# Hybrid decoder layer on eight cores: the feed-forward part as a pipeline over groups of 4, 4, 3, 3 and 3 tiles

### Which function is being tuned?

```python
def rms_norm(x, g):
    y = x * lax.rsqrt(jnp.mean(x * x, axis=-1, keepdims=True) + EPS)
    return y * g
...
def hybrid_layer(x, ...):                     # x: (rows, 1024)
    ...                                       # mixer: projection, GLA heads, S5 heads, output projection
    x = x + rms_norm(mix, g_post_mix)
    h = rms_norm(x, g_pre_ffn)
    f = (jax.nn.silu(h @ w_gate) * (h @ w_up)) @ w_down    # D_FF = 2816
    x = x + rms_norm(f, g_post_ffn)
```

### Which lines change?

Four things change, all behind the barrier. The gate and up weights are loaded in four column slices each and the down weight in two row halves, every one with a buffer name of its own; gate and half of down are issued on SyncE's queue, up and the other half on ScalarE's, and all stand behind the loads of the first two tiles and ahead of those of the third and fourth. The groups are 4, 4, 3, 3, 3 tiles (the sample tile is in the last one), h2T is doubled, and the norms and transposes of the next group are recorded among the gate and up slices of this one. The down product waits for actT slice by slice, and its two PSUM banks are read by one instruction of 1024 columns; its norm uses Ln and Exp as the other norm does. The second half of the norm before the transposes moves from ACT to DVE, and the eight copies out of the transposes become two, on DVE. The eight PSUM banks become views of one tensor, and three small constants are placed so that the feed-forward part may use the other mixer constants' room.

```diff
@@ -213,7 +213,8 @@
     NW = 53000
     arena_t = es.enter_context(nc.sbuf_tensor("arena", [128, NW], F32))
     AR = Arena(arena_t, NW)
-    banks = [es.enter_context(nc.psum_tensor("bank%d" % i, [128, 512], F32)) for i in range(8)]
+    psum_t = es.enter_context(nc.psum_tensor("bank", [128, 4096], F32))
+    banks = [psum_t[:, 512 * i:512 * i + 512] for i in range(8)]
     bank_bufs = [Buf("bank%d" % i) for i in range(8)]
     bank_rr = [0]
 
@@ -282,8 +283,11 @@
 
     MV = [0, 1, 2, 3, 4, 8, 12, 16, 20, 24, 28, 32]
     NM = len(MV)
+    identb = AR.alloc([128], BF16); b_identb = Buf("identb")
+    gpf_col = AR.alloc([8], F32)
+    eps_t = AR.alloc([1], F32); b_eps = Buf("eps")
+    FFN_MARK = AR.mark()
     identf = AR.alloc([128], F32); b_identf = Buf("identf")
-    identb = AR.alloc([128], BF16); b_identb = Buf("identb")
     onesb = AR.alloc([128], BF16); b_onesb = Buf("onesb")
     masks = {}
...
-    gpm_col = AR.alloc([8], F32); gpf_col = AR.alloc([8], F32); b_gcol = Buf("gcol")
+    gpm_col = AR.alloc([8], F32); b_gcol = Buf("gcol")
...
-    eps_t = AR.alloc([1], F32); b_eps = Buf("eps")
...
@@ -1004,98 +1007,149 @@
             dma("sp", s5imp, tB[0:16, 128:256], [b_tB], [], b_tB)
     S.barrier()
 
-    AR.reset(PERSIST_MARK)
+    AR.reset(FFN_MARK)
+    GMAX = 512
     gpf_row = AR.alloc([D], F32); b_gpf_row = Buf("gpf_row")
-    dma("sp", gpf_row, g_post_ffn.partition_broadcast(128), [], [b_gpf_row], b_gpf_row)
     wg = AR.alloc([8, DFF], BF16)
     wu = AR.alloc([8, DFF], BF16)
     wd = AR.alloc([NFF, D], BF16)
-    GT = 512
-    h2T = AR.alloc([8, GT], BF16); b_h2T = Buf("h2T")
-    actT = AR.alloc([NFF, GT], BF16); b_actT = Buf("actT")
-    x1r = [AR.alloc([D], F32) for _ in range(2)]; b_x1r = [Buf("x1r0"), Buf("x1r1")]
-    sgt = [AR.alloc([GT], F32) for _ in range(2)]; b_sgt = [Buf("sgt0"), Buf("sgt1")]
+    h2T = [AR.alloc([8, GMAX], BF16) for _ in range(2)]; b_h2T = [Buf("h2T0"), Buf("h2T1")]
+    actT = AR.alloc([NFF, GMAX], BF16); b_actT = [Buf("actT%d" % i) for i in range(NFF)]
+    NX = 3
+    x1r = [AR.alloc([D], F32) for _ in range(NX)]; b_x1r = [Buf("x1r%d" % i) for i in range(NX)]
+    sgt = [AR.alloc([GMAX], F32) for _ in range(2)]; b_sgt = [Buf("sgt0"), Buf("sgt1")]
     ot = [AR.alloc([D], F32) for _ in range(2)]; b_ot = [Buf("ot0"), Buf("ot1")]
     fhn = [AR.alloc([D], BF16) for _ in range(2)]; b_fhn = [Buf("fhn0"), Buf("fhn1")]
     fst = [AR.alloc([8], F32) for _ in range(2)]; b_fst = [Buf("fst0"), Buf("fst1")]
     fst2 = [AR.alloc([8], F32) for _ in range(2)]; b_fst2 = [Buf("fst20"), Buf("fst21")]
 
-    b_wgh = [Buf("wgh0"), Buf("wgh1")]
-    b_wuh = [Buf("wuh0"), Buf("wuh1")]
-    b_wdh = Buf("wdh")
+    FFC = [(0, 6), (6, 12), (12, 17), (17, 22)]
+    slice_of = {}
+    for si, (a_, e_) in enumerate(FFC):
+        for f_ in range(a_, e_):
+            slice_of[f_] = si
+    b_wgs = [Buf("wgs%d" % i) for i in range(4)]
+    b_wus = [Buf("wus%d" % i) for i in range(4)]
+    b_wds = [Buf("wds0"), Buf("wds1")]
+    wg_v = wg_b.rearrange("(k p) c -> p k c", p=128)
+    wu_v = wu_b.rearrange("(k p) c -> p k c", p=128)
+    wd_v = wd_b.rearrange("(k p) c -> p k c", p=128)
+
     def issue_ffn_weight_loads():
-        for hh in range(2):
-            cs_ = slice(hh * 1408, (hh + 1) * 1408)
-            for kt in range(8):
-                rs_ = slice(kt * 128, (kt + 1) * 128)
-                dma("sp", wg[:, kt, cs_], wg_b[rs_, cs_], [b_cvg], [b_wgh[hh]], b_wgh[hh])
-                dma("sp", wu[:, kt, cs_], wu_b[rs_, cs_], [b_cvu], [b_wuh[hh]], b_wuh[hh])
-        for kt in range(NFF):
-            dma("sp", wd[:, kt, :], wd_b[kt * 128:(kt + 1) * 128, :], [b_cvd], [b_wdh], b_wdh)
-
-
-    groups = [(g * GT, GT, yp, g * GT) for g in range(SEQ // GT)] + [(SEQ, 128, ys, 0)]
-    oi = 0
-    xi_ = 0
-    for (row0, ng, ydst, yrow0) in groups:
...
-        if row0 == 0:
-            issue_ffn_weight_loads()
+        for si, (a_, e_) in enumerate(FFC):
+            cs_ = slice(a_ * 128, e_ * 128)
+            dma("sp", wg[:, :, cs_], wg_v[:, :, cs_], [b_cvg], [b_wgs[si]], b_wgs[si])
+            dma("act", wu[:, :, cs_], wu_v[:, :, cs_], [b_cvu], [b_wus[si]], b_wus[si])
+        dma("sp", wd[:, 0:11, :], wd_v[:, 0:11, :], [b_cvd], [b_wds[0]], b_wds[0])
+        dma("act", wd[:, 11:22, :], wd_v[:, 11:22, :], [b_cvd], [b_wds[1]], b_wds[1])
+        dma("sp", gpf_row, g_post_ffn.partition_broadcast(128), [], [b_gpf_row], b_gpf_row)
+
+    tiles = [(t * 128, yp, t * 128) for t in range(SEQ // 128)] + [(SEQ, ys, 0)]
+    sizes = [4, 4, 3, 3, 3]
+    groups = []
+    for n_ in sizes:
+        groups.append(tiles[:n_]); tiles = tiles[n_:]
+    xi = [0]
+    pair_i = [0]
+    gu_i = [0]
+
+    def load_x1(row0):
+        k = xi[0] % NX
+        xi[0] += 1
+        dma("sp", x1r[k], x1d[row0:row0 + 128, :], [], [b_x1r[k]], b_x1r[k])
+        return x1r[k], b_x1r[k]
+
+    def next_pair():
+        k = 4 + 2 * (pair_i[0] % 2)
+        pair_i[0] += 1
+        return k
+
+    def rstd_of(s_, bs):
+        act(s_[:, 1:2], s_[:, 0:1], AF.Ln, [bs, b_eps], [bs], bias=eps_t, scale=1.0 / D)
+        act(s_[:, 2:3], s_[:, 1:2], AF.Exp, [bs], [bs], scale=-0.5)
+
+    ni = [0]
+
+    def norm_a(row0):
+        i = ni[0] % 2
+        ni[0] += 1
+        X1, bX1 = load_x1(row0)
+        H_, bH = fhn[i], b_fhn[i]
+        s_, bs = fst[i], b_fst[i]
+        act(H_, X1, AF.Square, [bX1], [bH, bs], accum=s_[:, 0:1])
+        rstd_of(s_, bs)
+        ts("dve", H_, X1, s_[:, 2:3], None, ALU.mult, None, [bX1, bs], [bH])
+        return H_, bH
+
+    def norm_b(H_, bH, hs, j):
+        k = next_pair()
+        for half in range(2):
+            bk, bb_ = banks[k + half], bank_bufs[k + half]
+            pe([(bk[:, q * 128:(q + 1) * 128], H_[:, (half * 4 + q) * 128:(half * 4 + q + 1) * 128], identb, True, True)
+                for q in range(4)], [bH, b_identb], [bb_])
+            tt("dve", h2T[hs][:, half * 4:half * 4 + 4, j * 128:(j + 1) * 128],
+               bk.rearrange("p (q t) -> p q t", q=4),
+               gpf_col[:, half * 4:half * 4 + 4].unsqueeze(2).to_broadcast([128, 4, 128]), ALU.mult,
+               [bb_, b_gcol], [b_h2T[hs]])
+
+    def gate_up(ff, hs, ng):
+        k = 2 * (gu_i[0] % 2)
+        gu_i[0] += 1
+        bkg, bbg, bku, bbu = banks[k], bank_bufs[k], banks[k + 1], bank_bufs[k + 1]
+        fs = slice(ff * 128, (ff + 1) * 128)
+        pe([(bkg[:, 0:ng], wg[:, kt, fs], h2T[hs][:, kt, 0:ng], kt == 0, kt == 7) for kt in range(8)],
+           [b_wgs[slice_of[ff]], b_h2T[hs]], [bbg])
+        pe([(bku[:, 0:ng], wu[:, kt, fs], h2T[hs][:, kt, 0:ng], kt == 0, kt == 7) for kt in range(8)],
+           [b_wus[slice_of[ff]], b_h2T[hs]], [bbu])
+        sgl, bsgl = sgt[ff % 2], b_sgt[ff % 2]
+        act(sgl[:, 0:ng], bkg[:, 0:ng], AF.Silu, [bbg], [bsgl])
+        tt("dve", actT[:, ff, 0:ng], sgl[:, 0:ng], bku[:, 0:ng], ALU.mult, [bsgl, bbu], [b_actT[ff]])
+
+    oi = [0]
+
+    def down(j, row0, ydst, yrow):
+        i = oi[0] % 2
+        oi[0] += 1
+        O, bO = ot[i], b_ot[i]
+        s_, bs = fst2[i], b_fst2[i]
+        X1, bX1 = load_x1(row0)
+        k = next_pair()
+        js = slice(j * 128, (j + 1) * 128)
+        for half in range(2):
+            bk, bb_ = banks[k + half], bank_bufs[k + half]
+            hs_ = slice(half * 512, (half + 1) * 512)
+            for (a_, e_) in ((0, 11), (11, 18), (18, NFF)):
+                pe([(bk, actT[:, ff, js], wd[:, ff, hs_], ff == 0, ff == NFF - 1) for ff in range(a_, e_)],
+                   [b_actT[ff] for ff in range(a_, e_)] + [b_wds[0 if e_ <= 11 else 1]], [bb_], skip=True)
+        PP = psum_t[:, 512 * k:512 * k + 1024]
+        pb = [bank_bufs[k], bank_bufs[k + 1]]
+        act(O, PP, AF.Square, pb, [bO, bs], accum=s_[:, 0:1])
+        rstd_of(s_, bs)
+        stt("dve", O, PP, s_[:, 2:3], gpf_row, ALU.mult, ALU.mult, pb + [bs, b_gpf_row], [bO])
+        tt("dve", O, O, X1, ALU.add, [bO, bX1], [bO])
+        dma("sp", ydst[yrow:yrow + 128, :], O, [bO], [], bO)
+
+    pend = [norm_a(t[0]) for t in groups[0][0:2]]
+    issue_ffn_weight_loads()
+    for j, t in enumerate(groups[0]):
+        H_, bH = pend[j]
+        norm_b(H_, bH, 0, j)
+        if j + 2 < len(groups[0]):
+            pend.append(norm_a(groups[0][j + 2][0]))
+    for gi, grp in enumerate(groups):
+        hs = gi % 2
+        ng = 128 * len(grp)
+        nxt = groups[gi + 1] if gi + 1 < len(groups) else []
+        held = {}
         for ff in range(NFF):
-            bkg, bbg = pbank()
-            pe([(bkg[:, 0:ng], wg[:, kt, ff * 128:(ff + 1) * 128], h2T[:, kt, 0:ng], kt == 0, kt == 7) for kt in range(8)],
-               [b_wgh[ff // 11], b_h2T], [bbg])
-            bku, bbu = pbank()
-            pe([(bku[:, 0:ng], wu[:, kt, ff * 128:(ff + 1) * 128], h2T[:, kt, 0:ng], kt == 0, kt == 7) for kt in range(8)],
-               [b_wuh[ff // 11], b_h2T], [bbu])
...
+            gate_up(ff, hs, ng)
+            if ff >= 2 and (ff - 2) % 4 == 0 and (ff - 2) // 4 < len(nxt):
```

(19 more changed lines are left out.)

### What does the profiler show before the change?

One profiled execution on the slowest core, in us unless ns is written; L12 is line 12 of the kernel. 1 busy time (PEld: TensorE's weight loads), 2 busy tenths in 40 slices (PEclk: granted clock), 3 DMA queues, 4 the chain that ended last, 5 costly groups with the idle time before them and its releaser, 6 DMA issues.

```text
span 2378.4 us, 26048 instructions; the slowest of 8 cores (2357.4 to 2378.4 us)
## 1 busy us (share of the span) xinstructions
PE 1289.6 (54%) x8808; PEld 784.2 (33%) x8808; DVE 785.2 (33%) x1667; ACT 677.0 (28%) x1296; POOL 52.7 (2%) x146
## 2 busy tenths in 40 slices
PE   0004545026555564655557465624297496793985
PEld 0004444024334342433435243312143242341434
DVE  0064201124536344453534436363122112122121
ACT  0210313124333252333424233222311312213112
POOL 0320001000000000000000000000000000000000
PEclk9999957556666776666667666757599698896997
DMA  0520894311010010101001010101542102002011
GB/s 17 168 65 0 102 129 75 70 34 36 1 54 1 17 37 0 54 1 53 1 4 51 0 54 1 36 1 35 179 129 85 53 1 97 10 18 89 1 54 37
DMA packets 42534, 110.03 MB, mean 46 GB/s; under 512 B 10121, under 2 KB 18674, under 8 KB 40450
## 3 DMA queue, kind: packets, MB, share of 16 engines
q1 hardware_dynamic: 38098, 90.80, 12.3%
q0 software_dynamic: 1472, 17.30, 5.8%
q10 hardware_dynamic: 2832, 0.26, 0.1%
HBM read 105.31 MB, written 37.63 MB: 60 GB/s over the span
## 4 chain that ended last, share of the span: by engine, by line
PE 46%; ACT 15%; DMA 15%; DVE 13%; issue 8%; SPq 1%; DVEq 1%; ACTq 0%; POOL 0%; POOLq 0%
PE bank L239 41%; DVE arena L254 7%; ACT arena L251 6%; PE bank L237 5%; ACT arena L266 4%; DMA arena<-wd_bf 2%; DVE arena L262 2%; ACT L251 2%; DMA arena<-sgla 2%; DMA arena<-wu_bf 2%; DMA arena<-xp 2%; DVE arena L258 2%; DMA arena<-w_in 1%; DMA arena<-x_scratch 1%; DMA arena<-s_c_re 1%
## 5 line engine op out<-in xcount | busy, mean ns | idle before, releaser
L239 PE MATMUL bank<-arena 128*128 128x512 bf16 (+13 forms) x7036 | 1148.7, 331 | 895.5 <-DVE arena L254 186.4
L239 PEld LDWEIGHTS bank<-arena 128*128 128x128 bf16 (+7 forms) x7036 | 690.5, 124 | 1345.2 <-issue 1038.6
L254 DVE TENSOR_TENSOR arena<-arena 128x256 f32<-128x256 f32 (+7 forms) x824 | 356.2, 436 | 361.3 <-ACT arena L251 262.7
L251 ACT ACTIVATE arena<-bank 128x512 f32<-128x512 f32 (+7 forms) x355 | 171.1, 487 | 586.3 <-PE bank L239 570.0
L237 PE MATMUL bank<-arena 128*64 128x64 bf16 (+6 forms) x1772 | 144.4, 273 | 180.2 <-ACT arena L266 169.5
L251 ACT ACTIVATE arena<-arena 128x1 f32<-128x1 f32 (+7 forms) x188 | 100.1, 533 | 263.8 <-DVE arena L262 107.0
L237 PEld LDWEIGHTS bank<-arena 128*64 128x64 bf16 (+2 forms) x1772 | 94.0, 124 | 235.4 <-issue 222.3
L254 DVE TENSOR_TENSOR arena<-arena,bank 128x512 bf16<-128x512 f32 (+1 forms) x110 | 66.9, 608 | 284.5 <-PE bank L239 266.6
L262 DVE SCALAR_TENSOR_TENSOR arena<-arena,bank 64x128 f32<-64x128 f32 (+2 forms) x232 | 82.5, 356 | 208.5 <-PE bank L239 159.2
L251 ACT ACT_TABLE_LOAD x85 | 109.1, 1283 | 89.1 <-PE bank L239 60.4
L266 ACT CAST arena<-bank 64x256 bf16<-64x256 f32 (+7 forms) x166 | 70.1, 422 | 141.9 <-PE bank L239 139.9
(11 more groups left out here) (29 smaller groups left out, 216.7 us busy)
## 6 DMA issues: line engine op xcount, KB each, us to landing
arena<-x_scratch SPq DMA_DIRECT2D x34, 512.0 KB, 4.4
arena<-xp SPq DMA_DIRECT2D x32, 512.0 KB, 4.2
x_scratch<-arena SPq DMA_DIRECT2D x17, 512.0 KB, 2.9
arena<-w_in SPq DMA_DIRECT2D x8, 1032.0 KB, 9.5
yp<-arena SPq DMA_DIRECT2D x16, 512.0 KB, 3.1
wg_bf<-w_gate POOLq DMA_DIRECT2D x8, 704.0 KB, 12.7
wu_bf<-w_up POOLq DMA_DIRECT2D x8, 704.0 KB, 13.2
wd_bf<-w_down POOLq DMA_DIRECT2D x22, 256.0 KB, 4.2
```

The lines of the kernel that those rows point to most:

```text
L239: ins = e.matmul(o, lhsT=l, rhs=r, start=st, stop=sp_)
L251: return S.op("act", lambda e: e.activation(out, in_, func, **kw), reads, writes)
L254: return S.op(eng, lambda e: e.tensor_tensor(out, a, b, op), reads, writes)
```

### How fast was the old version?

| | |
|---|---|
| time, median of 3 runs | 2369.66 us (2368.44 to 2371.74) |
| span of the profiled execution, slowest core (7); no other time of it is given | 2378.4 us (8 cores: 2357.4 to 2378.4) |
| granted TensorE clock over that span, core 7 | 0.755 |
| busy PE / DVE / ACT / POOL | 1289.6 / 785.2 / 677.0 / 52.7 us |
| chain that ended last | PE 46%, ACT 15%, DMA 15%, DVE 13%, issue 8% |
| DMA over the span | 110.03 MB, mean 46 GB/s |
| part behind the barrier, 1662 to 2378.4 us | PE busy 516.8 us of 716.4, granted clock 0.85 |

### What was predicted before the run?

Behind the barrier TensorE was taken as the bound, standing still between groups. Gate start at 1742, a 505 us stream and a 14 us tail gave a 2261 us span, 117 less than 2378.4: 2252 us, range 2218 to 2282.

### What happened to the run time?

The edit saved 5.6% of the run time.

| | before | after |
|---|---|---|
| time, median of 4 runs | 2369.05 us (2368.34 to 2371.74) | 2238.27 us (2233.69 to 2318.3) |
| the same without the disturbed run of 2318.3 us | | 2234.51 us (2233.69 to 2242.03) |
| ratio | | 0.9437, 95% interval 0.9416 to 0.9458 |
| span of the slowest core | 2378.4 us (core 7) | 2233.0 us (core 0; 8 cores: 2215.2 to 2233.0) |
| profiled execution's own time | not given | 2234.51 us |

What follows compares the result with a forecast made beforehand.

Steps and rivals of the forecast that it cites:

- the gaps between groups: TensorE's standstill from a down product to the next gate: three of 40 us and one of 20, forecast to go.
- the 9.3 us wait for the down weight: TensorE's wait for the down weight behind the barrier, 9.3 us, forecast to go.
- nearly all norm chains on ScalarE: What the prediction took to fill the 40.2 us gap between a down product and the next gate.
- the stream at 505 us: Matmul stream from first gate: 492 us of matmuls, 7 for 13 tiles' transposes, 6 for late x1 loads.
- 6 of stalls: An estimate of 6 us for two late x1 loads at the starts of 3-tile groups.
- a tail of 14: Time behind the last matmul, forecast at about 14 us.
- the start get worse: Tiles 3 and 4 load behind 9.2 MB of weights, so gate starts near 1742 instead of 1711 us.
- 71 us for 17.8 MB: Time for nearly all loads at the start to move, taking 250 GB/s against 194 before, counted after 1664.
- 1742: Forecast start of gate in us on the timeline, against 1711 before.
- whether a queue serves in order: Condition on the start: if the queue let small loads through, start near 1700 and time near 2210 us.
- strongest way to slower: Clock of 0.75 in the matmul stream: 492 us become 656, time about 2416 us; slower overall given 0.03.
- 2261: Forecast span in us: gate start 1742, stream 505, tail 14; 117 us less than 2378.4.

### Why was the prediction right?

Main cause: the next group's norms and transposes run inside gate and up, where ScalarE and VectorE had room (before, 10.2 and 12.4 us busy in 60 us of gate and up), so TensorE no longer stands still between groups. Before, the gaps from the end of a down product to the next gate were 40.2, 41.3, 40.4 and 19.9 us, 142 in all, with 13 us of transposes in them. After, gate follows down at once, and TensorE waits 5.4 us in the whole stream from the first gate to the last down product. With the norms put back behind the down products, and all else as changed, the kernel took 2320.6 us: 85 of the 133 us gained were lost again.

The account from the first x1 load to the end of the span, before 715.4 us and after 579.3 us: the start of gate is 19.1 us later (66.9 against 47.9 us), TensorE's waits from there on are 136.3 us less (5.4 against 141.7: the gaps without their transposes 128.6, the down weight 9.3, small ones 3.7), its matmuls and transposes 17.6 us less (512.8 against 495.1), the tail 1.3 us less; together 136.1 us less.

Point by point:

- The prediction had the gaps between groups and the 9.3 us wait for the down weight go. They went. It took the gaps for "nearly all norm chains on ScalarE". They were not: in each some 10 us (42 of 142) passed before the first x1 tile was there, because its load stood in SyncE's order behind the last tile's store. It also left out that the gaps go in two ways. With the overlap undone they were 84 us in all, not 142: the tiles' transposes, once 7.0 us apart, then came some 2 us apart. The changed kernel copies eight transposes out in two VectorE instructions, does half of the norm's work on VectorE and not on ScalarE, has a third x1 buffer and 3-tile groups; together these took some 58 us of the gaps, and no run tells them apart. The overlap took the other 79. None of this changed the forecast, since the overlap hides the chain and the load either way.
- The prediction had the stream at 505 us (492 of matmuls, 7 of transposes, 6 of stalls) and a tail of 14. The stream ran 500.5 us, from 1720.67 to 2221.17. A 3-tile gate/up took 57.4 us (58.3 forecast), a down tile 9.54. Two late x1 loads at the starts of 3-tile groups stopped TensorE for 3.2 and 2.2 us. The tail was 11.8 us.
- The prediction had the start get worse, because two x1 loads stand behind 9.2 MB of weights. Right in mechanism, and the term that was mis-sized: gate was to start 79 us after the first x1 load and started 67 us after it. The third x1 load was issued 38 us after the first, since SyncE was held that long by issuing the weights, and its data came 59 us after the first was issued. The prediction's 71 us for 17.8 MB rested on 250 GB/s, for which it had no row; the DMA engines moved 309 to 319. Its 71 us after 1664 make 1735 and not 1742; the 7 us between are not stated, and data to gate took 8.1 us. With the four x1 loads ahead of the weights (and a fourth x1 buffer), gate started 45.7 us after the first of them.
- The prediction made this hang on whether a queue serves in order. The transfers on SyncE's queue landed in their order of issue: the last gate slice at 1692.8 us, half of the down weight at 1707.2, the post-norm gain at 1710.1 and the third x1 load at 1712.6, 20.7 us after it was issued (before, such a load took 4.6 us). The Trainium skill, "DMA: Bandwidth & Descriptors", section "Queues, rings and completion order", says that each DMA engine takes the descriptors of one queue's ring in order. The runs agree: the same 512 KB load waited for megabytes in front of it, and issued ahead of them the four such loads landed within 7.5 us each.
- What the prediction did not see is the second limit at the start. ScalarE, which has the norms to do, issues up and half of down, and its five issue instructions held it for 31 us. With the x1 loads first it was this that held the third norm; with loads and norms both first and the down weight put off, the time fell to 2209.6 us (ratio 0.9323). So the change gave away about 27 us at its start.
- The prediction's strongest way to slower was a granted clock of 0.75 in the stream. It did not come: over 501 us of unbroken matmuls the granted clock was 0.99. Before, it was 0.51 in a gap between groups (1841 to 1878 us) and 0.85 over the whole part behind the barrier.
- The larger weight transfers are a small part. Alone in the kernel before they gave a ratio of 0.9972, about 7 us.

The forecast of 2252 us was 14 us above the median of all four runs and 18 above that of the undisturbed three. The span was 28 us under its forecast (2261 against 2233): 12 us by the start of gate, 9 by the mixer part, 5 by the stream and 2 by the tail. The 9 us were not foreseen. They hardly enter the miss of the time, since the span before, from which the forecast subtracts, was itself 9 us above the median time. The mixer's work is unchanged, and the last of its matmuls on the profiled executions' eight cores started between 1636 and 1660 us before and between 1635 and 1650 after; in the profiles of the four experiments it was between 1627 and 1654 us.

### What carries over to other kernels?

Work that one engine does alone between two matmul phases belongs inside the phases, in their order of issue, with its loads early enough. Price it by the gap that it leaves on TensorE, not by its own length. When bulk loads become unchained, look at what small load is issued behind them, and at which compute engine has to issue them: here gate started 21 us earlier with the small loads issued first, and 27 us earlier still with the norms ahead of the issuing as well and the down weight later. Before crediting the overlap with a whole gap, see how much of the gap a shorter chain would take, and how much is a load that waits for its turn.

### What did the runs show of the hardware?

- Issuing a large transfer did not always take 0.3 us. The old transfers of 352 KB took 0.32 to 0.43 us each to issue, one or two at a time. Of the changed kernel's, the first two of 1.5 MB on ScalarE took 0.4 and 1.0 us, the next two, of 1.25 MB, 11.3 and 8.1, and one of 2.75 MB behind them 10.3. On SyncE four of the same sizes took 15.2 us, one of 2.75 MB 8.3, and one of 512 KB behind it 13.7. The engine did nothing else meanwhile. With the down weight put off, ScalarE issued the same 2.75 MB in 0.37 us, 13.7 us after its last issue, though two transfers of 1.25 MB had not landed yet. What may be in flight before an issue is held is not shown.
- The Trainium skill, "DMA: Bandwidth & Descriptors", section "Issuing engines are not separate DMA queues", says that transfers run on the same 16 DMA engines whichever engine issues them. Its section "Rules for kernel authors" says that spreading them brings no bandwidth and only saves issue time. No run here had all weights on one queue, so neither the bandwidth nor the saving is shown. What is shown is a cost for an engine with work of its own: ScalarE's 31 us of issuing stood ahead of two norms, and in the run with loads and norms first 21 us of it ahead of the first Silu.
- Each norm placed among the Silus costs ScalarE two more table loads of 1.28 us (37 loads behind the barrier, against 15 before). The two stalls of the stream, of 3.2 and 2.2 us, have such loads in them, but each began with a norm's wait for its x1 load.
